# A decoder layer on eight cores: a new order of loads, casts and copies in its front, and finer waits in its tail

### What does this kernel compute?

```python
D_MODEL, BATCH, SEQ = 1024, 8, 2048

def rmsnorm(x, w):
    xf = x.astype(jnp.float32)
    r = lax.rsqrt(jnp.mean(xf * xf, axis=-1, keepdims=True) + NORM_EPS)
    return (xf * r).astype(x.dtype) * w

def reference(x, norm_w, w_in, ...):
    ...
        h = rmsnorm(x, norm_w[l])
        proj = h @ w_in[l]          # conv gates, Q, six K/V sets, branch gates, z, merge gates
        ...
        y_a = short_conv_mixer(h_a, b_a, c_a, z_a, conv_w[l], conv_b[l]) @ w_proj_a[l]
        o_b = nsa_attention(q, k_c, v_c, k_s, v_s, k_w, v_w, gates, ...)   # k_c, v_c: compressed keys and values
        y_b = (o_b * jax.nn.silu(z_b)) @ w_proj_b[l]
        g = jax.nn.sigmoid(g_mix).reshape(B, T, N_MIXERS, D_MODEL)
        mixed = g[:, :, 0] * y_a + g[:, :, 1] * y_b
        x = x + mixed @ w_out[l]
    return rmsnorm(x, final_norm_w)
```

### What does the change do?

In the front, the blocks KC, VC and Q of group 0 are loaded unconverted in SyncE's queue, between x's tiles (KC and VC behind the first four tiles, Q behind the sixth), into two float32 buffers that lie where the convolution's weights come later; GpSimd casts them to bfloat16. All sixteen hT copies are VectorE's. The small constants follow x's last tile in the queue, and GpSimd starts the loads of the further weights when x's last tile has landed, where it waited for the eighth normalized tile before. In the tail, the wait for the last attention output stands ahead of the fourth product (bank 3), and the waits for the last three projections ahead of the sixth (bank 5), where all stood ahead of the first. The residual additions wait for each half (512 columns) of the output projection by itself. The last tile's mean square is computed in two halves that the square root adds, and its final product and store are made in two halves.

```diff
@@ -334,6 +334,8 @@
     xts = [ar("xt%d" % i, [128, D], F32) for i in range(NX)]
     nwb = ar("nwb", [128, D], F32)
     junk = ar("junk", [128, D], BF16)
+
+    wraw = [nc.alloc_sbuf_tensor_at("s_wraw%d" % i, [128, 8, 256], F32, offset=base + at_wc + 8192 * i) for i in range(2)]
     xns = [nc.alloc_sbuf_tensor_at("s_xn%d" % i, [128, D], BF16, offset=base + at_u + 2048 * i) for i in range(4)]
@@ -365,6 +367,7 @@
     sem = nc.alloc_semaphore
     l_id, l_cst, l_kcvc, l_aug, l_cw1, l_gn, l_nw, l_fnw, l_up = [
         sem("ld_" + n) for n in ("ident", "cst", "kcvc", "kaug", "w1", "wgn", "nw", "fnw", "qup")]
+    l_raw, s_cast = [sem("ld_wraw%d" % i) for i in range(2)], sem("wa_cast")
     l_x = [sem("ld_x%d" % i) for i in range(NX)]
     l_q = [sem("ld_qaug%d" % i) for i in range(4)]
     l_wa = [sem("ld_wa%d" % i) for i in range(4)]
@@ -392,9 +395,15 @@
     s_pr, s_o1, s_o2, s_ob = [sem(n) for n in ("prod", "o_add1", "o_add2", "obt")]
     s_pt, s_sg0, s_sg1, s_m, s_mb, s_mix = [sem(n) for n in ("tail_mm", "sig0", "sig1", "mix_a", "mix_b", "mixT")]
     s_po, s_xadd, s_fs, s_fq, s_fr, s_fo = [sem(n) for n in ("out_mm", "resid", "fmeansq", "frms", "frrms", "fout")]
-
-
-    wa_at = {name: (i % 4, i // 4 + 1) for i, name in enumerate(WA_BLOCKS)}
+    s_half = sem("fmeansq_half")
+
+
+    wa_slot = {name: i % 4 for i, name in enumerate(WA_BLOCKS)}
+
+    def wa_ready(name):
+
+        i = WA_BLOCKS.index(name)
+        return (s_cast, i + 1) if i < 3 else (l_wa[i % 4], 16 * (i // 4 + (1 if i % 4 == 3 else 0)))

     def wa_last_job(i):
...
@@ -656,20 +664,23 @@
             for k in range(8):
                 mm = tensor.matmul(PS[banks[hf]][:, :], mixs[(tt // 4) % 2][:, k, (tt % 4) * 128:(tt % 4 + 1) * 128], wos[hf][:, k, :],
                                    start=(k == 0), stop=(k == 7))
-        mm.then_inc(s_po, 1)
+            mm.then_inc(s_po, 1)

     def pe_tail():

         tensor.wait_ge(s_exp, N_STEPS)
-        tensor.wait_ge(s_O, 128)
-        for j in DENSE[-JOB_BANKS:]:
-            tensor.wait_ge(*read_out(j))
         for it, (half, cp, tg, c) in enumerate(TAIL):
             for q, blk in enumerate((0, 2, 1, 3)):
                 m = 4 * it + q
                 if m % 64 >= 6:

                     tensor.wait_ge((s_sg0, s_m, s_sg1, s_mb)[(m - 6) % 4], (m - 6) // 4 + 1)
+                elif m == 3:
+
+                    tensor.wait_ge(s_O, 128)
+                elif m == 5:
+                    for j in DENSE[-JOB_BANKS:]:
+                        tensor.wait_ge(*read_out(j))
                 elif half:

                     tensor.wait_ge(s_xadd, 2 * (5 + m % 64 // 2) + m % 2 + 1)
@@ -702,10 +713,6 @@
         scalar.activation(junk[:, :], xts[tt % NX][:, :], AF.Square, scale=1.0 / 32, accum_out=stat[:, tt:tt + 1]).then_inc(s_ms, 1)
         scalar.wait_ge(s_ms, tt + 1)
         scalar.activation(stat[:, 16 + tt:17 + tt], stat[:, tt:tt + 1], AF.Sqrt, bias=EPS).then_inc(s_rt, 1)
-
-    def act_hT(tt):
-        scalar.wait_ge(s_xT, tt + 1)
-        scalar.copy(hT[:, :, tt * 128:(tt + 1) * 128], psbf(0).rearrange("p (k t) -> p k t", k=8)).then_inc(s_hTe, 1)

     def act_job(j):
         if j.kind in ("K", "V", "n", "o", "c", "b"):
@@ -736,21 +743,13 @@

         scalar.wait_ge(l_id, 16)
         scalar.activation(stat[:, 111:112], ident[:, 0:1], AF.Sqrt)
-        for tt in range(4):
+        for tt in range(7):
             act_square(tt)
-            if tt == 2:
-                act_hT(0)
-        act_square(4)
-        act_hT(2)
-        act_square(5)
-        act_square(6)
         at = 0
         for tg in range(4):
             for q in range(4):
                 act_job(FRONT[at])
                 at += 1
-                if tg < 3 and q % 2 == 0:
-                    act_hT(4 * tg + 4 + q)
                 if 4 * tg + q + 7 < 16:
                     act_square(4 * tg + q + 7)
             if tg < 3:
@@ -798,6 +797,19 @@
         scalar.wait_ge(s_zs, 32)

         def mean_square(tt):
+            if tt == 15:
+
+                for hf in range(2):
+                    scalar.wait_ge(s_xadd, 2 * tt + hf + 1)
+                    scalar.activation(junk2[:, 512 * hf:512 * hf + 512], xr[tt % 4][:, 512 * hf:512 * hf + 512], AF.Square, scale=1.0 / 32,
+                                      accum_out=stat[:, 108 + hf:109 + hf]).then_inc(s_fs, 1)
+                    if hf == 0:
+                        scalar.wait_ge(s_fs, 16)
+                        scalar.activation(stat[:, 110:111], stat[:, 108:109], AF.Identity, bias=EPS).then_inc(s_half, 1)
+                scalar.wait_ge(s_fs, 17)
+                scalar.wait_ge(s_half, 1)
+                scalar.activation(stat[:, 85:86], stat[:, 109:110], AF.Sqrt, bias=stat[:, 110:111]).then_inc(s_fq, 1)
+                return
             scalar.wait_ge(s_xadd, 2 * tt + 2)
             scalar.activation(junk2[:, :], xr[tt % 4][:, :], AF.Square, scale=1.0 / 32, accum_out=stat[:, 50 + tt:51 + tt]).then_inc(s_fs, 1)
             scalar.wait_ge(s_fs, tt + 1)
@@ -904,14 +916,15 @@

     def dve_hT(tt):
         vector.wait_ge(s_xT, tt + 1)
-        vector.tensor_copy(hT[:, :, tt * 128:(tt + 1) * 128], psbf(1).rearrange("p (k t) -> p k t", k=8)).then_inc(s_hTo, 1)
+        vector.tensor_copy(hT[:, :, tt * 128:(tt + 1) * 128], psbf(tt % 2).rearrange("p (k t) -> p k t", k=8)).then_inc((s_hTe, s_hTo)[tt % 2], 1)

     def dve_front():
         vector.wait_ge(l_nw, 16)
-        for tt in range(6):
+        dve_xn(0)
+        for tt in range(1, 5):
             dve_xn(tt)
-            if tt in (2, 4):
-                dve_hT(tt - 1)
+            dve_hT(tt - 1)
+        dve_xn(5)
         at = 0
         for tg in range(4):
             for q in range(4):
@@ -919,7 +932,7 @@
                 at += 1
                 if 4 * tg + q + 6 < 16:
                     dve_xn(4 * tg + q + 6)
-                if tg < 3 and q % 2:
+                if tg < 3:
                     dve_hT(4 * tg + 4 + q)
             if tg < 3:
                 at += 2
@@ -1010,11 +1023,23 @@

     def dve_residual(tt):
         banks = out_banks(tt)
-        vector.wait_ge(s_po, tt + 1)
         vector.wait_ge(l_xr[tt % 4], 16 * (tt // 4 + 1))
         for hf in range(2):
             cols = slice(hf * 512, (hf + 1) * 512)
+            vector.wait_ge(s_po, 2 * tt + hf + 1)
             vector.tensor_tensor(xr[tt % 4][:, cols], PS[banks[hf]][:, :], xr[tt % 4][:, cols], op=ALU.add).then_inc(s_xadd, 1)
+
+    def dve_last():
+
+        vector.wait_ge(s_fq, 16)
+        vector.reciprocal(stat[:, 105:106], stat[:, 85:86]).then_inc(s_fr, 1)
+        vector.wait_ge(s_fr, 16)
+        vector.wait_ge(s_xadd, 32)
+        vector.wait_ge(t_out[1], 16 * 7)
+        for hf in range(2):
+            cols = slice(hf * 512, (hf + 1) * 512)
+            vector.scalar_tensor_tensor(out=os_[1][:, cols], in0=xr[3][:, cols], scalar=stat[:, 105:106], in1=fnw[:, cols],
+                                        op0=ALU.mult, op1=ALU.mult).then_inc(s_fo, 1)

     def dve_final(tt):
         vector.wait_ge(s_fq, tt + 1)
@@ -1040,7 +1065,7 @@
             vector.wait_ge(s_m, it + 1)
             vector.wait_ge(s_mb, it + 1)
             if it == 16:
-                vector.wait_ge(s_po, 8)
+                vector.wait_ge(s_po, 16)
             vector.tensor_tensor(mixs[tg % 2][:, c, :], sgs[p][0][:, :], sgs[p][1][:, :], op=ALU.add).then_inc(s_mix, 1)
             if it == 7:
                 vector.wait_ge(s_job, len(JOBS) + 1)
@@ -1050,7 +1075,10 @@
                     dve_residual(8 * half + i)
                     if i:
                         dve_final(8 * half + i - 1)
-                dve_final(8 * half + 7)
+                if half:
+                    dve_last()
+                else:
+                    dve_final(7)


     def load_wa(i):
@@ -1069,18 +1097,18 @@
         gpsimd.dma_start(out=wt[i][:, :, :], in_=dr["w_tail"][i // 4, i % 4]).then_inc(l_wt[i], 16)

     def pool_front():
-
-        gpsimd.wait_ge(l_x[0], 16)
-        for i in range(3):
-            load_wa(i)
         for V2 in V2s:
             gpsimd.memset(V2[:, :, :, 64:65], 1.0).then_inc(s_ones, 1)
-
-        gpsimd.wait_ge(s_xn, 8)
+        for i in range(3):
+            gpsimd.wait_ge(l_raw[i % 2], 16 * (i // 2 + 1))
+            gpsimd.tensor_copy(wa[i][:, :, :], wraw[i % 2][:, :, :]).then_inc(s_cast, 1)
+
+        gpsimd.wait_ge(l_x[5], 32)
         gpsimd.dma_start(out=wgn[:, :, :], in_=dr["w_gn"]).then_inc(l_gn, 16)
         for tile, name in ((pek, "pe_k"), (pev, "pe_v"), (w1k, "w1k"), (w1v, "w1v"), (w2k, "w2k"), (w2v, "w2v")):
             gpsimd.dma_start(out=tile[...], in_=dr[name]).then_inc(l_cw1, 16)
         load_wa(3)
+        gpsimd.wait_ge(s_cast, 3)
         load_conv(0)

     def pool_combine(G):
@@ -1158,17 +1186,27 @@
                 sync.wait_ge(s_xn, tt - NX + 1)
             sync.dma_start(out=xts[tt % NX][:, :], in_=xv[tt]).then_inc(l_x[tt % NX], 16)

+        def load_raw(i):
+            if i >= 2:
```

(42 more changed lines are left out.)

### What did one profiled run look like?

One profiled execution on the slowest core, in us unless ns is written; L12 is line 12 of the kernel. 1 busy time (PEld: TensorE's weight loads), 2 busy tenths in 40 slices (PEclk: granted clock), 3 DMA queues, 4 the chain that ended last, 5 costly groups with the idle time before them and its releaser, 6 DMA issues.

```text
span 1149.2 us, 29296 instructions; the slowest of 8 cores (1144.3 to 1149.2 us)
## 1 busy us (share of the span) xinstructions
PE 1091.2 (95%) x10248; PEld 649.2 (56%) x10248; DVE 577.6 (50%) x1220; ACT 682.6 (59%) x1309; POOL 277.5 (24%) x333
## 2 busy tenths in 40 slices
PE   2898999999999999989999999999999999999997
PEld 1466666665666665666666566666564444444443
DVE  2735565554557454555554457565543233633236
ACT  3962677877767877767787776777771111321113
POOL 0200053150351514065325026360507000000000
PEclk9999999999999999999999999999999999999999
DMA  9971300003110200132020006302305932720006
GB/s 215 243 128 23 62 7 22 15 13 66 39 35 25 40 26 7 38 51 52 21 43 22 11 22 107 75 12 56 102 20 153 191 70 74 270 96 1 1 1 220
DMA packets 39496, 76.77 MB, mean 67 GB/s; under 512 B 4915, under 2 KB 24115, under 8 KB 39099
## 3 DMA queue, kind: packets, MB, share of 16 engines
q0 software_dynamic: 10224, 27.41, 14.7%
q1 hardware_dynamic: 29131, 47.48, 13.4%
HBM read 85.52 MB, written 16.78 MB: 89 GB/s over the span
## 4 chain that ended last, share of the span: by engine, by line
PE 90%; issue 3%; DVE 3%; ACT 2%; DMA 2%; SPq 0%; DVEq 0%; ACTq 0%
PE psb L684 19%; PE psb L496 19%; PE psb L579 13%; PE psb L606 9%; PE psb L449 9%; PE psb L470 5%; PE psb L657 5%; PE psb L582 2%; PE psb L458 2%; DMA s_xt<-x 2%; PE psb L568 1%; PE psb L600 1%; PE psb L585 1%; ACT s_Pb L789 1%; PE psb L583 1%
## 5 line engine op out<-in xcount | busy, mean ns | idle before, releaser
L789 ACT ACTIVATE s_Pb<-psb 128x512 bf16<-128x512 f32 (+1 forms) x864 | 462.2, 579 | 188.2 <-PE psb L583 95.5
L496 PE MATMUL psb<-s_hT,s_wc 128*128 128x512 bf16 x1024 | 262.6, 378 | 0.0
L606 PEld LDWEIGHTS psb<-s_V,s_Pb 128*128 128x128 bf16 x3296 | 190.0, 97 | 122.0 <-issue 20.9
L606 PE MATMUL psb<-s_V,s_Pb 128*128 128x65 bf16 x3296 | 240.5, 193 | 9.7 <-ACT s_Pb L789 6.8
L579 PE MATMUL psb<-s_Q,s_KS 104*128 104x512 bf16 (+3 forms) x576 | 191.4, 346 | 3.8 <-DVE s_Q L882 3.8
L1093 POOL TENSOR_TENSOR s_prod<-s_O_st,s_coef 128x768 f32<-128x768 f32 x64 | 96.4, 1506 | 324.5 <-DVE s_coef L980 324.5
L496 PEld LDWEIGHTS psb<-s_hT,s_wc 128*128 128x128 bf16 x1024 | 91.8, 97 | 82.2 <-issue 1.8
L449 PE MATMUL psb<-s_hT,s_wa 128*128 128x512 bf16 x512 | 128.9, 385 | 7.5 <-DVE s_hT L907 7.5
L684 PE MATMUL psb<-s_hT,s_wt 128*128 128x512 bf16 x512 | 121.4, 380 | 2.2 <-DVE s_O_st L969 2.2
L969 DVE COPY s_O_st<-psb 128x260 f32<-128x260 f32 x128 | 54.5, 426 | 95.2 <-PE psb L606 84.9
L579 PE MATMUL psb<-s_Q,s_KW 104*128 104x384 bf16 (+2 forms) x384 | 100.8, 289 | 0.1
(11 more groups left out here) (125 smaller groups left out, 1554.1 us busy)
## 6 DMA issues: line engine op xcount, KB each, us to landing
s_xt<-x SPq DMA_DIRECT2D x16, 512.0 KB, 17.8
s_wc<-w_conv POOLq DMA_DIRECT2D x32, 256.0 KB, 8.4
s_wt<-w_tail POOLq DMA_DIRECT2D x16, 512.0 KB, 19.1
s_xr<-x SPq DMA_DIRECT2D x16, 512.0 KB, 5.8
out<-s_os SPq DMA_DIRECT2D x16, 512.0 KB, 3.5
s_wa<-w_att POOLq DMA_DIRECT2D x14, 512.0 KB, 7.0
scr_a<-s_oas SPq DMA_DIRECT2D x32, 128.0 KB, 1.8
scr_b<-s_obs SPq DMA_DIRECT2D x16, 256.0 KB, 2.2
```

The costliest lines, as they stand in the source:

```text
L496: mm = tensor.matmul(bank[:, :], wc[s][:, k, :], hT[:, k, tcols(j.b)], start=(k == 0), stop=(k == 7))
L606: mm = tensor.matmul(acc[:, i * 65:(i + 1) * 65], P[:, at:at + 128], V2s[s.g % 2][:, p.kt, vb, :], start=(s.first and p.off == 0 and i == ...
L789: scalar.activation(P[:, 0:s.width], bank[:, 0:s.width], AF.Exp).then_inc(s_exp, 1)
```

### What were the times without the change?

| | before |
|---|---|
| median of three runs | 1151.4 us |
| the profiled execution's own time | 1150.32 us |
| its span on the slowest core (core 3) | 1149.2 us |
| spans of the eight cores | 1144.3 to 1149.2 us |
| TensorE busy | 1091.2 us (95%) |
| ScalarE busy | 682.6 us (59%) |
| VectorE busy | 577.6 us (50%) |
| GpSimd busy | 277.5 us (24%) |
| chain that ended last | TensorE 90%, issue 3%, VectorE 3%, ScalarE 2%, DMA 2% |

### What was expected?

TensorE carries 90% of the chain that ended last, so the gain was read from its waits. Tail's start 3.0, plus last tile 1.2, less front 0.5, made 3.7 us gained: 1147.7 us, between 1143.5 and 1151.2.

### Did it help?

Run time stayed within half a per cent, down by 0.33%.

The changed kernel takes 1147.7 us (median of seven runs); the kernel before, run beside it, 1152.0 us. The ratio is 0.9967 with a 95% interval of 0.9953 to 0.9980: faster by 0.33%, some 3.8 us. One of the seven runs of each kernel, 1183.2 us before and 1265.3 us after, was in a slower state of the chip and is left out of the ratio.

A forecast was written before the change was run, and what follows sets the result against it.

The forecast's parts named there:

- the term for the front: Front: VectorE's two more copies per four tiles lose about 1.3 us, ScalarE gives back about 1 us; net 0.5 us lost.
- The tail's start: Start of the tail: TensorE's 2.2 us pause gone, and about half of 1.7 us of slow matmuls; 3.0 us gained.
- The last tile: End of the tail: first half added while the second is multiplied, square, product and store cut in two; about 1.2 us gained.
- The first job: Start of the front: waits for the fourth hT copy, behind the fifth tile; expected within a microsecond of where it was.
- The strongest way to the other side: Front: x's fifth tile several microseconds late, VectorE pacing every group; 6 us lost against 4 gained, 1153.8 us; slower, chance 0.12.

### Why was the prediction right?

The forecast was 1147.7 us, faster; measured were 1147.7 us and a ratio of 0.9967 (0.9953 to 0.9980). That the two times agree to 0.1 us is chance: the forecast started from 1151.4 us, the kernel before took 1152.0 us beside the change, and the term for the front hides two errors of more than a microsecond that cancel. The main cause of the gain is the tail, and in it the pause at its start: with the waits at the tail's start alone moved behind the first products, and nothing else changed, the kernel took 1147.4 us, ratio 0.9958 (0.9940 to 0.9976); with the whole tail alone 1147.6 us, 0.9956; with the new front alone 1152.5 us, 0.9998 (0.9987 to 1.0010).

- The tail's start was put at 3.0 us: 2.2 for TensorE's pause, and half of the 1.7 us by which the first sixteen matmuls were slow, "if they were slow because of the pause". Measured, as the mean of the eight cores: pause from 2.3 us to none, the tail's matmuls 0.8 us shorter. The condition holds: before, four of eight cores ran the tail 1.7 us slower than the others, at a granted clock of 0.66 over the 5 us behind the pause; without the pause all eight took 276.7 to 276.9 us. That it was half is luck: in the run with the new front and the old tail all eight cores lost the 1.7 us. The Trainium skill, "TensorE: Matmul & The Clock Gate", section "Part 1: The HAM clock gate", says that the clock follows how busy the array has been, between half and full rate; this trace agrees, with 0.66 behind the pause on core 3 and 1.00 from 868.3 us on.
- The last tile was put at 1.2 us: measured 0.9 (7.5 to 6.6 us from the last matmul to the end). About right.
- The first job was expected within a microsecond of where it was: 1.1 us later (25.0 to 26.1 us). About right, and it cost nothing: the second group of tiles starts at 43.3 us before and after.
- The front as a whole was put at 0.5 us lost: about 1.3 us in one group, since VectorE makes all copies of the transposed tiles (hT), less about 1 us that ScalarE, relieved of its half of them, would give back in the first group. (The two give 0.3 us; the sum used 0.5.) That term was mis-sized, and two errors cancelled in it. The first is the price of the copies. The longer wait in one group was sized right: from the second group's first job to the third's it took 14.65 us instead of 13.46 on the five cores that lost no clock there. But no relief came: the first group did go from 18.3 to 17.2 us, and with ScalarE's copies given back it took 16.3. And the longer wait costs TensorE's clock behind it, which the forecast left out: the third group waits 2.31 us instead of 1.16 on seven cores, and six of the eight then took 20.7 us instead of 19.05 to the gates. With the even-numbered copies given back to ScalarE, and all else of the change kept, the kernel took 1143.4 us, ratio 0.9928 (0.9910 to 0.9946): the copies cost about 4.5 us, 4.2 us of it in the stretch up to the gates (74.6 against 78.8 us).
- The second: the prediction did not look at the gates. Before, TensorE stopped there for 0.5 to 1.9 us on five of eight cores with no semaphore to wait for; after, on none, and from gates to attention it is 13.6 us instead of 15.2. It is the later start of GpSimd's loads that does it: with GpSimd's earlier start put back alone, six of eight cores paused again (up to 18.7 us for that stretch, 15.7 on average), and in all other runs with the late start no core paused for more than 0.24 us. By what those loads stop TensorE is not shown. So the front's real sum was small, as forecast, but out of a loss of 3.0 us up to the gates and a gain of 1.6 us in them, where the forecast had 1.3 and 1.0.
- The strongest way to the other side was x's fifth tile several microseconds late, with VectorE, all the copies on it and GpSimd's casts beside it, pacing every front group: 6 us lost against 4 gained. (From 1151.4 us that gives 1153.4, not the 1153.8 written.) The tile was not late: 22.04 us on the slowest core, 22.44 before. VectorE's copies were the right mechanism, at about 4.5 us; the casts were not part of it, since they were still there when the copies were shared. The loss was met by the 1.6 us in the gates and by the new order of loads, with which, the copies shared, the gates start at 74.6 us instead of 75.8.

### What carries over to other kernels?

A wait that stands ahead of a whole stage should be split by the buffers it protects: the first products here needed none of what they waited for, and the pause cost its own length and, on half of the cores or more, a slower clock behind it. Before moving work to the engine that already releases the critical waits, count its cycle per tile (3.02 us for VectorE here) against that of the engine it feeds (2.17 us for TensorE): relieving ScalarE gave nothing back here, since TensorE waited for VectorE. And read the stretches that a change does not name: GpSimd's later loads took 1.6 us out of the gates, a stretch that the forecast left out.

### What did the runs show of the hardware that was not expected?

- A pause of 2.2 to 2.4 us of TensorE at the tail's start was followed by a granted clock of 0.66 over the next 5 us, a mix of its two levels of 1.2 and 2.4 GHz, on four of eight cores before the change and on all eight with the new front alone. One of 2.31 us in the front brought the clock down on six of the seven cores that had it. Each cost about 1.7 us more in the stretch behind it, and equal pauses did not do the same on every core. Waits of 1.16 us in the same place of the front left the next matmuls at full speed on all eight cores.
- The issue of one load of 128 KB on SyncE's queue took 31 us beside GpSimd's loads, 11 us where these started later (44.3 us on core 7 instead of 37.5 on core 3), and 0.35 us where SyncE was held back until 67 us before it. The Trainium skill, "DMA: Bandwidth & Descriptors", section "Queues, rings and completion order", says that each DMA engine takes turns between the queues that have work for it; the issue was long where GpSimd's loads were under way beside it, which is in line with that, but no run here shows the turns.
- TensorE's stop in the gates, up to 4.07 us idle with "issue" as its releaser, came only on cores that had no load of instructions (queue 8) in the 3 us ahead of the gates: 26 of 33 such cores in all executions on record, none of the 31 others. The coincidence does not show the cause.
- On core 7 GpSimd's first cast of 128x2048 elements took 2.44 us and the others 1.89. The first began at 17.40 us, while VectorE's normalizing product (16.80 to 18.08 us, two inputs in SBUF) was still running. The Trainium skill, "SBUF — State Buffer", section "Who interferes with whom", says that such a product and a GpSimd instruction that reads SBUF exclude each other; the trace agrees in size, with 0.55 us more where the product still had 0.68 us to run. The other way round, on core 3, a product that began 0.03 us behind a cast took 2.94 us instead of 1.28:

```profile
26.07 1.89 POOL L1104 CAST s_wa<-s_wraw 128x2048 bf16<-128x2048 f32 x1 [4.04 <-DMA s_wraw<-w_att]
26.10 2.94 DVE L837 SCALAR_TENSOR_TENSOR s_xn<-s_xt,s_stat,s_nwb 128x1024 bf16<-128x1024 f32 x1 [0.17 <-DVE s_stat L833]
```

No run was made to test it.
